# Attention and state-space outputs turned feature-major by DMA instead of on TensorE, in a hybrid decoder block

**Profile.** The page is one execution under the profiler, slowest core; times in us unless marked ns, Lnnn a source line. Parts: engine busy times, 40 slices in busy tenths (PEclk is TensorE's granted clock), DMA queues, the critical chain, the costliest instruction groups (busy, mean ns, idle before and its releaser), DMA issues.

```text
span 2099.2 us, 36577 instructions; the slowest of 8 cores (2083.5 to 2099.2 us)
## 1 busy us (share of the span) xinstructions
PE 1939.0 (92%) x11496; PEld 1011.8 (48%) x11496; DVE 946.9 (45%) x1970; ACT 871.0 (41%) x1720; POOL 356.1 (17%) x645
## 2 busy tenths in 40 slices
PE   3888668799999999879999999999999999999998
PEld 2555446544444667644444444444444444444443
DVE  5984747655555448754454323231323232232312
ACT  4666537725545656863243132222323232323211
POOL 1665635400002235640000300000000000000000
PEclk9999879999999999999999999999999999999999
DMA  7625357673445434665144894030312112130301
GB/s 177 158 71 141 101 171 213 166 153 95 141 156 129 115 76 116 183 139 131 71 133 129 167 203 122 11 102 29 91 51 80 62 56 85 31 110 23 98 1 61
DMA packets 133754, 228.04 MB, mean 109 GB/s; under 512 B 66112, under 2 KB 89920, under 8 KB 129472
## 3 DMA queue, kind: packets, MB, share of 16 engines
q1 hardware_dynamic: 124288, 179.04, 26.7%
q0 software_dynamic: 9280, 46.66, 13.2%
HBM read 205.48 MB, written 57.39 MB: 125 GB/s over the span
## 4 chain that ended last, share of the span: by engine, by line
PE 74%; DVE 6%; DMA 6%; ACT 5%; issue 5%; SPq 2%; POOL 1%; DVEq 0%; ACTq 0%; POOLq 0%
PE bank L1694 14%; PE bank L1701 14%; PE bank L1731 14%; PE bank L1323 8%; PE bank L1455 4%; PE bank L831 4%; PE bank L635 2%; PE bank L1428 2%; PE bank L1433 2%; PE bank L839 2%; DMA wg<-wqkv 1%; PE bank L1421 1%; SPq L479 1%; DMA xst<-x 1%; PE bank L884 1%
## 5 line engine op out<-in xcount | busy, mean ns | idle before, releaser
L1694 PE MATMUL bank<-h2fm,wgu 128*128 128x512 bf16 x1408 | 332.6, 379 | 0.0
L1701 PE MATMUL bank<-h2fm,wgu 128*128 128x512 bf16 x1408 | 332.6, 379 | 0.0
L1672 DVE TENSOR_TENSOR actb<-silu,bank 128x512 bf16<-128x512 f32 x176 | 121.0, 687 | 424.8 <-PE bank L1701 411.4
L1731 PE MATMUL bank<-wd,actb 128*128 128x512 bf16 x1342 | 290.9, 379 | 0.5 <-DVE xr L1652 0.5
L1636 ACT ACTIVATE silu<-bank 128x512 f32<-128x512 f32 x176 | 105.1, 597 | 405.5 <-PE bank L1694 405.3
L1323 PE MATMUL bank<-h_fm,dpw 128*128 128x512 bf16 x1024 | 237.6, 385 | 2.8 <-ACT sA L1469 2.8
L1694 PEld LDWEIGHTS bank<-h2fm,wgu 128*128 128x128 bf16 x1408 | 137.6, 98 | 166.3
L1701 PEld LDWEIGHTS bank<-h2fm,wgu 128*128 128x128 bf16 x1408 | 137.5, 98 | 166.4
L1731 PEld LDWEIGHTS bank<-wd,actb 128*128 128x128 bf16 x1342 | 131.0, 98 | 159.3 <-issue 1.0
L831 PE MATMUL bank<-wg,h_fm 128*128 128x512 bf16 x768 | 190.0, 392 | 13.7 <-DMA wg<-wqkv 10.7
L989 ACT ACTIVATE prob<-bank,ob 128x256 bf16<-128x256 f32 (+1 forms) x384 | 136.4, 427 | 114.4 <-DVE ob L1081 88.7
(11 more groups left out here) (192 smaller groups left out, 2659.5 us busy)
## 6 DMA issues: line engine op xcount, KB each, us to landing
xst<-x SPq DMA_DIRECT2D x32, 512.0 KB, 7.4
xres<-x SPq DMA_DIRECT2D x32, 512.0 KB, 5.5
x1buf<-xres SPq DMA_DIRECT2D x32, 512.0 KB, 3.6
xf<-x1buf SPq DMA_DIRECT2D x32, 512.0 KB, 4.3
xr<-x1buf SPq DMA_DIRECT2D x32, 512.0 KB, 3.3
out<-xr SPq DMA_DIRECT2D x32, 512.0 KB, 2.9
maty<-ssm_mats SPq DMA_DIRECT2D x16, 896.0 KB, 6.9
dpw<-wdp POOLq DMA_DIRECT2D x8, 1664.0 KB, 14.9
```

Of the source, the lines that this page charges most:

```text
L1672: e.tensor_tensor(out=AC3[:, c, :], in0=silu[m % 2][:], in1=banks[2 + m % 2][:, :], op=ALU.mult).then_inc(sg["f_act"], 1)
L1694: ins = e.matmul(banks[m % 2][:, :], lhsT=W[:, kc, cs], rhs=H2[:, kc, :], start=kc == 0, stop=kc == 7)
L1701: ins = e.matmul(banks[2 + m % 2][:, :], lhsT=W[:, 8 + kc, cs], rhs=H2[:, kc, :], start=kc == 0, stop=kc == 7)
L1731: ins = e.matmul(bF[k % 3][:, :], lhsT=AC3[:, c, i * 128:(i + 1) * 128], rhs=WDF[c][:, half * 512:(half + 1) * 512], start=c == 0, stop=c ...
```

**Timings so far.**

- time, median of 3 runs (lowest to highest): 2152.61 us (2099.48 to 2391.31)
- time of the profiled execution: 2100.75 us
- span of its slowest core in the profile: 2099.2 us
- TensorE busy: 1939.0 us (92%)
- VectorE busy: 946.9 us (45%)
- ScalarE busy: 871.0 us (41%)
- GpSimd busy: 356.1 us (17%)
- mean granted TensorE clock, slowest core: 0.981
- chain that ended last: TensorE, VectorE, DMA, ScalarE: 74%, 6%, 6%, 5%

**Computes.**

```python
h = rmsnorm(x, norm_mix_g)
proj = h @ w_in                              # q, k, v of 12 heads; u of width 512; two gates of width 1024
# three head groups (dilations 1, 4, 16), each banded causal attention over blocks of 128
outs = jnp.stack(outs, axis=0)
alpha = jax.nn.softmax(jnp.stack(lses, axis=0), axis=0)
attn = jnp.sum(alpha[..., None] * outs, axis=0).reshape(B, S, 256).astype(x.dtype)
attn_d = attn @ w_attn_out                   # 256 -> 1024
y = jax.nn.gelu(y.reshape(B, S, 512))        # y: state-space model over u, 32 groups of 16 channels
z = y @ w_glu                                # 512 -> 2048
ssm_out = z[..., :1024] * sigmoid(z[..., 1024:])
merged = gate[:, :, 0] * attn_d + gate[:, :, 1] * ssm_out
x = x + merged @ w_out
x = x + (silu(rmsnorm(x, norm_ffn_g) @ w_ffn_gate) * (rmsnorm(x, norm_ffn_g) @ w_ffn_up)) @ w_ffn_down
return rmsnorm(x, norm_final_g)
```

**Modification.** The transposes of `attm` and `Y` on TensorE, and the copies out of their banks on ScalarE and VectorE, are taken out. Each `attm` block is stored to `attb` in DRAM, token by token, and each quarter of `Y` (128 channels) to `yb`; DMA transpositions bring them back as `AT3` and `YA3`. All are issued from SyncE. In the merge stage the attention product now comes after the two state-space products of its column block.

```diff
@@ -75,6 +75,8 @@
     att = nc.dram_tensor("att", [2, NSEQ * S, 264], F32).ap()
+    attb = nc.dram_tensor("attb", [NSEQ * S, 256], BF16).ap()
+    yb = nc.dram_tensor("yb", [NSEQ, 4, S, 128], BF16).ap()
     kpad = nc.dram_tensor("kpad", [8, 4, 16, 31 * 16], BF16).ap()
...
@@ -658,11 +660,8 @@
                     e.wait_ge(sg["c_m"], 2 * n)
-                elif o % 2 == 0:
+                else:
                     e.wait_ge(sg["c_gelu"], 2 * (n - 1))
-                else:
-                    e.wait_ge(sg["c_ycopyD"], q * 4 + (o - 3) // 2 + 1)
-                    e.wait_ge(sg["c_ycopyA"], q * 4 + (o - 3) // 2 + 1)
                 for dst, c0 in ((bC[0], 0), (bC[1], 64)):
...
@@ -691,14 +690,6 @@
                     ins.then_inc(sg["c_y"], 1)
-            if t in YT_AT[q]:
-                ch = YT_AT[q][t]
-                e.wait_ge(sg["c_gelu"], 2 * (q * 8 + 2 * ch + 2))
-                for i in range(2):
-                    for s_ in range(8):
-                        ins = e.transpose(bfv(bC[i])[:, s_ * 128:(s_ + 1) * 128], Y4[:, i * 8 + s_, ch * 128:(ch + 1) * 128], identb[:])
-                    ins.then_inc(sg["c_ytr"], 1)
-
...
@@ -718,12 +709,6 @@
                                  in_=bC[i][:, :].rearrange("p (g s c) -> p g s c", g=2, s=L), func=AF.Gelu).then_inc(sg["c_gelu"], 1)
-            if t in YT_AT[q]:
-                ch = YT_AT[q][t]
-                e.wait_ge(sg["c_ytr"], q * 8 + ch * 2 + 2)
-                e.activation(out=YA3[:, ch, :].rearrange("p (m s) -> p m s", s=L)[:, :, 8:16],
-                             in_=bfv(bC[1]).rearrange("p (s m) -> p m s", s=8), func=AF.Copy).then_inc(sg["c_ycopyA"], 1)
-
...
@@ -754,12 +739,6 @@
                 e.tensor_tensor(out=m1[:], in0=m1[:], in1=m2[:], op=ALU.add).then_inc(sg["c_sum"], 1)
-            if t in YT_AT[q]:
-                ch = YT_AT[q][t]
-                e.wait_ge(sg["c_ytr"], q * 8 + ch * 2 + 1)
-                e.tensor_copy(out=YA3[:, ch, :].rearrange("p (m s) -> p m s", s=L)[:, :, 0:8],
-                              in_=bfv(bC[0]).rearrange("p (s m) -> p m s", s=8)).then_inc(sg["c_ycopyD"], 1)
-
...
@@ -894,8 +873,6 @@
                     e.wait_ge(sg["b_fold"], q * 32 + ix - G1)
-                if ix >= G2 + 2:
-                    e.wait_ge(sg["b_attn"], q * 16 + ix - G2 - 1)
                 for h in range(4):
...
@@ -903,16 +880,6 @@
                 ins.then_inc(sg["b_pv"], 1)
-
-            def attn_tr(ix):
-                k = q * 16 + ix - G2
-                e.wait_ge(sg["b_attm"], k + 1)
-                e.wait_ge(sg["b_fold"], q * 32 + min(ix + 2, NBLK) - G1)
-                if ix > G2:
-                    e.wait_ge(sg["b_attn"], k)
-                for j in range(2):
-                    ins = e.transpose(bAT[:, j * 128:(j + 1) * 128], attm[ix % 2][:, j * 128:(j + 1) * 128], identb[:])
-                ins.then_inc(sg["b_attr"], 1)
...
@@ -946,16 +911,12 @@
                     pv(ix - 1)
-            attn_tr(NBLK - 3)
             pt(NBLK - 1)
             pe_c(e, q, T_TAIL)
             pe_gate_early(e, q, GATES_END[q][0])
             pv(NBLK - 1)
             pe_c(e, q, T_TAIL + 1)
-            attn_tr(NBLK - 2)
-            pe_gate_early(e, q, GATES_END[q][1])
-            attn_tr(NBLK - 1)
-            for k in GATES_END[q][2:]:
+            for k in GATES_END[q][1:]:
                 pe_gate_early(e, q, k)
...
@@ -1001,14 +962,6 @@
-            def attn_copy(ix):
-                r_ = BLOCKS[ix][2]
-                if q == 0 and ix == G2:
-                    e.wait_ge(sg["s_mats_out"], 8 * 64)
-                e.wait_ge(sg["b_attr"], q * 16 + ix - G2 + 1)
-                e.activation(out=AT3.rearrange("p j (i d) -> p j d i", d=16)[:, :, r_, :],
-                             in_=bAT.rearrange("p (j i) -> p j i", j=2), func=AF.Copy).then_inc(sg["b_attn"], 1)
-
             if q == 0:
...
@@ -1116,8 +1061,8 @@
                 e.wait_ge(sg["b_den"], k + 1)
-                if ix >= G2 + 2:
-                    e.wait_ge(sg["b_attr"], k - 1)
+                if k >= 2:
+                    e.wait_ge(sg[f"attm{ix % 2}_out"], 16 * (k // 2))
                 e.tensor_tensor(out=heads(attm[ix % 2][:]), in0=O3[:, :, 0:64], in1=den[:].unsqueeze(2).to_broadcast([128, 4, 64]),
...
@@ -1297,6 +1242,41 @@
                 sp_c(e, q, ix)
+                if ix in YOUT_AT[q]:
+                    sp_y_out(e, q, YOUT_AT[q][ix])
+                if ix - 2 in YOUT_AT[q]:
+                    sp_y_turn(e, q, YOUT_AT[q][ix - 2])
+                if ix - 2 >= G2:
+                    sp_attm_out(e, q, ix - 2)
+            sp_attm_out(e, q, NBLK - 2)
+            if q == 0:
+                sp_y_turn(e, q, 3)
+            sp_attm_out(e, q, NBLK - 1)
+            for p in range(2):
+                e.wait_ge(sg[f"attm{p}_out"], 16 * 8 * (q + 1))
+            for tb in range(4):
+                if tb >= 2:
+                    e.wait_ge(sg[f"attT{tb % 2}_in"], 16 * (2 * q + 1))
+                rows = slice(q * S + tb * 512, q * S + (tb + 1) * 512)
+                e.dma_start_transpose(out=AT3[:, :, tb * 512:(tb + 1) * 512], in_=attb[rows, :]).then_inc(sg[f"attT{tb % 2}_in"], 16)
+
+        def sp_attm_out(e, q, ix):
+
+            e.wait_ge(sg["b_attm"], q * 16 + ix - G2 + 1)
+            rows = attb[q * S:(q + 1) * S, :].rearrange("(i d) c -> d i c", d=16)[BLOCKS[ix][2]]
+            e.dma_start(out=rows, in_=attm[ix % 2][:]).then_inc(sg[f"attm{ix % 2}_out"], 16)
+
+        YOUT_AT = [{35: 0, 39: 1, 43: 2, 46: 3}, {31: 0, 35: 1, 39: 2, 42: 3}]
+
+        def sp_y_out(e, q, ch):
+
+            e.wait_ge(sg["c_gelu"], 2 * (q * 8 + 2 * ch + 2))
+            e.dma_start(out=yb[q, ch].rearrange("(m s) c -> m s c", s=L), in_=Y4[:, :, ch * 128:(ch + 1) * 128]).then_inc(sg["y_out"], 16)
+
+        def sp_y_turn(e, q, ch):
+
+            e.wait_ge(sg["y_out"], 16 * (q * 4 + ch + 1))
+            e.dma_start_transpose(out=YA3[:, ch, :], in_=yb[q, ch]).then_inc(sg["yT_in"], 16)
...
@@ -1331,8 +1311,7 @@
             if k == 1:
-                e.wait_ge(sg["c_ycopyD"], 4 * (q + 1))
-                e.wait_ge(sg["c_ycopyA"], 4 * (q + 1))
+                e.wait_ge(sg["c_gelu"], 16 * (q + 1))
             if k == 3:
...
@@ -1349,7 +1328,7 @@
                     load_dp(e, dp)
-            e.wait_ge(sg["b_attn"], 16 * (q + 1))
+            e.wait_ge(sg["b_attm"], 16 * (q + 1))
             e.dma_start(out=wos[:], in_=wout).then_inc(sg["wos_in"], 16)
...
@@ -1364,7 +1343,7 @@
-            e.wait_ge(sg["c_ytr"], 8 * (q + 1))
+            e.wait_ge(sg["y_out"], 16 * 4 * (q + 1))
             for tt in range(4):
...
@@ -1412,18 +1391,13 @@
                         e.wait_ge(sg["b_ptcopy"], (q + 1) * NBLK)
-                        e.wait_ge(sg["b_attn"], 16 * (q + 1))
-                    if n >= 1:
-                        e.wait_ge(sg["d_mulA"], n)
-                    if dc == 0 and n >= 1:
-                        e.wait_ge(sg["d_x1"], 2 * (q * 16 + tb * 4) - 1)
-                    for kc in range(2):
-                        ins = e.matmul(bAD[:, :], lhsT=W[:, 24 + kc, cs], rhs=AT3[:, kc, tsl], start=kc == 0, stop=kc == 1)
-                    ins.then_inc(sg["d_ad"], 1)
+                        e.wait_ge(sg["b_fold"], 32 * (q + 1))
                     if n >= 1:
                         e.wait_ge(sg["d_mulE"], 2 * n - 1)
                     if dc == 0 and n >= 1:
                         e.wait_ge(sg["d_x1"], 2 * (q * 16 + tb * 4))
+                    if tb == 0 and dc == 0:
+                        e.wait_ge(sg["yT_in"], 16 * 4 * (q + 1))
                     for kc in range(4):
...
@@ -1432,6 +1406,15 @@
                     ins.then_inc(sg["d_zb"], 1)
+                    if n >= 1:
+                        e.wait_ge(sg["d_mulA"], n)
+                    if dc == 0 and n >= 1:
+                        e.wait_ge(sg["d_x1"], 2 * (q * 16 + tb * 4) - 1)
+                    if dc == 0:
+                        e.wait_ge(sg[f"attT{tb % 2}_in"], 16 * (2 * q + tb // 2 + 1))
+                    for kc in range(2):
+                        ins = e.matmul(bAD[:, :], lhsT=W[:, 24 + kc, cs], rhs=AT3[:, kc, tsl], start=kc == 0, stop=kc == 1)
+                    ins.then_inc(sg["d_ad"], 1)
                 if tb == 0:
...
@@ -1470,6 +1453,9 @@
                     e.wait_ge(sg["d_zb"], n + 1)
+                    if tb == 0 and dc < 2:
+                        for k in range(2):
+                            e.wait_ge(sg[f"attm{k}_out"], 16 * 8 * (q + 1))
                     e.activation(out=sE[p][:], in_=bZB[:, :], func=AF.Sigmoid).then_inc(sg["d_sigE"], 1)
...
@@ -1534,7 +1520,7 @@
-                e.wait_ge(sg["d_zb"], 56 + 2 * dp + 2)
+                e.wait_ge(sg["d_ad"], 56 + 2 * dp + 2)
                 load_wgu(e, 1 + dp)
...
```

More of the change, by code:

```diff
@@ L562, in build_program @@
         bV, bT = bVT[:, 0:256], bfv(bVT)[:, 512:1024]
-        bO65, bAT = bOB[:, 0:260], bfv(bOB)[:, 768:1024]
+        bO65 = bOB[:, 0:260]
         G1, G2 = 16, 32
```

(10 more changed lines are left out.)

**Outcome.** New time over old: 1.0616, so slower.

| | before | changed |
|---|---|---|
| median (lowest to highest) | 2126.05 us (2098.06 to 2391.31, 4 runs) | 2234.01 us (2216.34 to 2249.6, 4 runs) |
| span of the slowest core | 2099.2 us | 2227.8 us |
| TensorE, VectorE, ScalarE busy | 1939.0, 946.9, 871.0 us | 1936.3, 926.1, 831.5 us |
| mean granted TensorE clock, slowest core | 0.981 | 0.948 |
| first attention product of the merge stage, sequence 0 | 420.0 us | 477.2 us |

The ratio is 1.0616 (95% interval 1.0489 to 1.0744): the change makes the kernel 6% slower. The ratio leaves disturbed runs out, so it isn't the quotient of the two medians. The copies out of TensorE's banks are gone. In the kernel before they took 48 us of ScalarE (32 of 1.25 us and 8 of 1.04 us) and 10 us of VectorE (8 of 1.21 us); the busy times of the two engines fell by 40 and 21 us. The time still grew by some 130 us: it must lie in waits.

What follows compares the result with a forecast made beforehand. No engine was taken as full; short waits between TensorE, VectorE and ScalarE tie the blocks, so removed work pays only in part. -15 (TensorE) - 8 (ScalarE copies) + 6 (hand-overs) = -17 us from 2100.75 us: 2084 us, range 2055 to 2135 us.

Steps and rivals of the forecast that it cites:

- The hand-over: From attention to the merge stage: last store 2.2 us plus transposition 3.1 us, of which about 3 us per sequence stay.
- The state-space transpositions fall under running blocks: In the last attention blocks: these transpositions, though twice as large, were hidden under running blocks and given no cost.
- 15 us of TensorE: Last attention blocks and hand-over: two thirds of the 23 us of removed TensorE transposes should leave the end.
- 8 us from ScalarE's copies: Copies into the feature-major tiles vanish: 8 us for both sequences, a third of TensorE's idle 12.0 + 11.2 us.
- the 23 us of the transposes: TensorE work removed over both sequences: 1.40 us per channel block and 0.37 us per attention block.
- The other side: Stores and transpositions queue behind weight and state loads, VectorE waits for output tiles, each hand-over stalls 30 us: 2140 us.
- Slower by over 2%: Whole kernel: the outcome of being slower by over 2%, chance 0.11, against 0.80 for within 2%.

**Why the prediction was wrong.**

**Direction and size.** 2084 us were forecast, 17 us less than before, with a range up to 2135 us. Measured were 2234.01 us, a ratio of 1.0616. The main cause: the results now pass through DRAM on the same DMA engines that GpSimd fills, in just these stretches, with the weights of the next stage, and VectorE and TensorE wait for them to land. With these loads cut small in both kernels, and two more of them moved later, the change cost 1.0023 instead of 1.0616.

**The hand-over, forecast to leave 3 us per sequence.** This step failed. It priced the last store by the stores of the attention sums `ob` (2.2 us) and the transposition by those of the feed-forward input `h2tm` (3.1 us), medians over the whole kernel before. In the hand-over of sequence 0 the DMA engines were busy all of the time (share 1.00 from 427 to 467 us), the last transposition of `y` held the queue for 39.65 us, and store and transposition of the attention output came after it. TensorE waited 40.1 us for `yact_fm` and 2.1 us for `attn_fm` there, and 17.4 us for `attn_fm` at the hand-over of sequence 1. With only the attention output by DMA it still waited 59.9 us at the two hand-overs; with small weight loads 10.3 us. The trace of the kernel before already had the warning. Its `ob` stores run from 59 to 850 us and its `h2tm` transpositions from 1078 to 1964 us, at mean DMA shares of 0.50 and 0.31; in the first 10 us of its merge stage of sequence 0, where the new transpositions would have to land, the share was 0.99 or more on every core (this row is core 4's; columns: window, length, busy time of TensorE, its weight loads, VectorE, ScalarE and GpSimd, clock, DMA share, GB/s):

```profile
420.00:430.00 10.00, 8.96 (x41) 3.79 (x41) 6.02 (x9) 5.61 (x10) 1.05 (x2) 1.00 0.99 157
```

The Trainium skill, "DMA: Bandwidth & Descriptors", section "Issuing engines are not separate DMA queues", says that transfers started by different engines run on the same 16 DMA engines and interleave. The trace agrees: the landing of one and the same 64 KB store on SyncE's queue takes 1.6 to 57.3 us with GpSimd's full loads and 1.6 to 8.8 us with the small ones.

**"The state-space transpositions fall under running blocks."** This failed too. They ran under the blocks, but not free of charge: they took 12.8 us of SyncE's in-order queue at the median and 39.65 us at the most, and the `attm` stores and state loads behind them came late. VectorE has two `attm` tiles, and waited 91.5 us for their stores on the slowest core, 64.1 us of it in one piece, and 48.1 to 69.1 us on the other seven. With the weight loads held back until the transpositions had landed, the issue fell to 2.6 us and the ratio to 1.0272, with 58.3 us of VectorE's wait left. With plain loads in the place of all transpositions the ratio was 1.0451: most of the loss isn't the transposing but the trip beside the weight loads.

The Trainium skill, "Advanced Engine Details and Errata", section "X-Bar Transpose (TRN2)", says that transposing DMAs are as fast as regular ones. For the median landing of `y` the runs agree, 15.0 us for both; for the slowest landing (62.6 against 28.4 us) and for the time that the issue holds the queue (12.8 against 0.44 us at the median) they don't.

**The gain, forecast as 15 us of TensorE and 8 us from ScalarE's copies.** The work did vanish: 192 transposes, and copies of 48 us on ScalarE and 10 us on VectorE. But even with small weight loads the change brought nothing. TensorE's busy time fell by 3.6 us there (1942.1 to 1938.5), not by the 23 us of the transposes. The granted clock was lower (0.969 on the slowest core against 0.982), above all in the blocks: 0.80 from 330 to 365 us against 1.00 without the change, and 0.87 against 1.00 from 870 to 910 us. New waits came too, from 330 to 500 and from 860 to 1000 us: 21.9 us at the second projection product of a block for VectorE's `qkT` copy (1.2 us without the change), and 10.3 us at the hand-overs. That the lower clock comes from these new gaps is argued from their standing together, not shown by a run of its own.

**The other side.** It was named: stores and transpositions queue behind weight loads and state loads, VectorE waits for its two output tiles, and each hand-over stalls 30 us, 2140 us. That was the mechanism. It was undersized: the stall was 42 us at one hand-over and 17 us at the other, but VectorE's waits within the blocks came on top, and on the slowest core a stretch of some 60 us ahead of the second hand-over in which nearly nothing ran. Slower by over 2% was given 0.11.

**What to carry to other kernels.**

Price a new DMA round trip by the DMA share and the loads in flight in the stretch where it will run, not by medians over the kernel; and ask how late it may land before an engine waits. A trip with two buffers of slack, or none as at a hand-over, shouldn't share a stretch with bulk prefetches. Work taken from an engine that isn't full is worth little, while the wait that replaces it is paid in full. Before moving a result through DRAM, shrink the neighbouring loads in one experiment: if that changes the verdict, their schedule is the thing to change first.

**What the runs showed of the hardware that wasn't expected.**

A DMA transposition from DRAM of 2048 x 128 bf16 held SyncE's queue on the slowest core for 1.3 to 3.1 us where no weight load had just been issued, 12.4 to 13.5 us just after one `dpw` load, and 39.65 us with four loads around it. Even with small weight loads it could be 8.6 us, so large weight loads aren't the only thing that counts. A plain load of the same bytes issued in 0.44 us in the same places, though both landed in 15.0 us at the median. Plain transfers weren't free of it: one 64 KB store held the queue for 23.84 us in the kernel with plain loads.

With one transposition of `y` and three loads of `dpw` in flight, some cores fell into a jam in which the DMA engines were counted full or nearly so (shares of 1.03 and 0.87) at 54 and 68 GB/s for about 60 us, and other cores with the same program didn't: with `y` alone by DMA the spans were 2093.6 us on core 5 and 2172.2 us on core 4. There the transfers behind were held as well, a 64 KB store for 50.88 us in the changed kernel and a state load for 58.40 us with `y` alone by DMA. The kernels with plain loads and with the weight loads held back showed no such stretch on any core. Why a core jams stays open; no run here tells.
